# Expert tiles of the last stage taken in alternating groups of four: computed hidden layers and stored ones

**Profile.** One profiled execution on the slowest core, in us unless ns is written; L12 is line 12 of the kernel. 1 busy time (PEld: TensorE's weight loads), 2 busy tenths in 40 slices (PEclk: granted clock), 3 DMA queues, 4 the chain that ended last, 5 costly groups with the idle time before them and its releaser, 6 DMA issues.

```text
span 1752.6 us, 29057 instructions
## 1 busy us (share of the span) xinstructions
PE 1668.2 (95%) x11329; PEld 1462.6 (83%) x11329; DVE 1345.5 (77%) x2740; ACT 706.1 (40%) x1090; POOL 608.7 (35%) x386
## 2 busy tenths in 40 slices
PE   7998888999899999999999999999999999999997
PEld 5876338987788889999998999999999998777885
DVE  5564864458399998999936668888888888888776
ACT  4112662214433334788853333333333333333333
POOL 0000001000146676323342235565566655442110
PEclk9999989999999999999999999999999999999998
DMA  6320001004233345464769788999999999999994
GB/s 235 96 88 21 1 1 51 4 3 156 68 94 115 115 136 157 148 244 183 274 262 341 249 271 315 375 343 344 365 344 363 350 348 312 385 389 347 328 320 150
DMA packets 126744, 380.88 MB, mean 217 GB/s; under 512 B 11920, under 2 KB 52240, under 8 KB 125584
## 3 DMA queue, kind: packets, MB, share of 16 engines
q1 hardware_dynamic: 80096, 207.80, 33.5%
q0 software_dynamic: 37728, 159.40, 24.8%
q10 hardware_dynamic: 8784, 11.83, 1.9%
HBM read 339.92 MB, written 39.06 MB: 216 GB/s over the span
## 4 chain that ended last, share of the span: by engine, by line
PE 52%; DVE 4%; DMA 4%; issue 0%; ACT 0%; POOL 0%; SPq 0%; DVEq 0%; ACTq 0%; POOLq 0%
PE ps L202 16%; PE ps L203 16%; PE ps L204 16%; PE ps L2089 4%; DMA mixed<-hidden_ahead 3%; DVE gated_cols L1985 1%; DMA gates<-gate_matrix 1%; DVE wout_raw L1985 1%; DVE wout_raw L1988 1%; DVE v_lo L2038 0%; DVE h L2008 0%; DVE h L2055 0%; DVE h L2062 0%; DVE hidden L2034 0%; POOL u_lo L1852 0%
## 5 line engine op out<-in xcount | busy, mean ns | idle before, releaser
L202 PE MATMUL ps<-v_hi,a_hi 128*128 128x512 f32 x768 | 299.7, 390 | 7.4 <-DVE a_lo L2041 5.2
L204 PE MATMUL ps<-v_hi,a_lo 128*128 128x512 f32 x768 | 298.9, 389 | 0.0
L203 PE MATMUL ps<-v_lo,a_hi 128*128 128x512 f32 x768 | 298.8, 389 | 0.0
L1869 POOL DMA_INDIRECT v_selected<-in_v,expert_index x128 | 183.7, 1435 | 296.3 <-DVE h L2008 282.7
L202 PE MATMUL ps<-xn_hi,u_hi 128*128 128x384 f32 (+1 forms) x800 | 274.4, 343 | 9.0 <-DMA sub_keys<-in_keys_t 3.6
L203 PE MATMUL ps<-xn_lo,u_hi 128*128 128x384 f32 (+1 forms) x800 | 271.7, 340 | 0.0
L204 PE MATMUL ps<-xn_hi,u_lo 128*128 128x384 f32 (+1 forms) x800 | 271.5, 339 | 0.0
L2038 DVE TENSOR_TENSOR v_lo<-wout_raw,v_hi 128x1024 fp32r<-128x1024 f32 x128 | 156.6, 1223 | 102.4 <-ACT v_hi L1954 101.6
L1860 POOL DMA_INDIRECT u_selected<-in_u_rows,expert_index x128 | 182.0, 1422 | 139.1 <-DVE hidden_selected L1995 112.5
L1954 ACT ACTIVATE v_hi<-wout_raw 128x1024 fp32r<-128x1024 f32 x128 | 135.0, 1054 | 134.3 <-PE ps L204 134.3
L1947 ACT ACTIVATE hidden<-ps 128x384 f32<-128x384 f32 x68 | 33.4, 491 | 360.8 <-PE ps L204 360.8
(11 more groups left out here) (308 smaller groups left out, 3122.4 us busy)
## 6 DMA issues: line engine op xcount, KB each, us to landing
wq_raw<-in_u_t SPq DMA_DIRECT2D x128, 512.0 KB
wout_raw<-in_v SPq DMA_DIRECT2D x128, 512.0 KB
gate_matrix<-gate_stage POOLq DMA_DIRECT2D x6, 4096.0 KB, 14.2
gates<-gate_matrix SPq DMA_DIRECT2D x32, 768.0 KB, 8.3
win_raw<-in_win_t SPq DMA_DIRECT2D x26, 512.0 KB
mixed<-hidden_ahead SPq DMA_DIRECT2D x60, 192.0 KB
wq_raw<-in_wq_t SPq DMA_DIRECT2D x16, 512.0 KB
hidden_ahead<-hidden_route ACTq DMA_DIRECT2D x30, 192.0 KB, 2.1
```

The costliest lines, as they stand in the source:

```text
L202: nc.tensor.matmul(out, w_hi, m_hi, start=first, stop=False)
L203: nc.tensor.matmul(out, w_hi, m_lo, start=False, stop=False)
L204: return nc.tensor.matmul(out, w_lo, m_hi, start=False, stop=last)
L1869: pool.indirect_dma_start(v_sel[:, k % GB, :], None, v_rows, bass.IndirectOffsetOnAxis(S.expert[:, k:k + 1], 0)).then_inc(s_vsel[k % GB], 16)
```

**Timings so far.**

| | before |
|---|---|
| median of three runs | 1758.01 us (1754.56 to 1759.83) |
| the profiled execution: its time, its span | 1754.38 us, 1752.6 us |
| TensorE matmul (PE) busy | 1668.2 us, 95% |
| VectorE (DVE) busy | 1345.5 us, 77% |
| ScalarE (ACT) busy | 706.1 us, 40% |
| GpSimd (POOL) busy | 608.7 us, 35% |
| read from and written to HBM | 339.92 MB, 39.06 MB |
| share of TensorE in the chain that ended last | 52% |
| share of the loads of stored hidden values in it | 3% |

**Reference program.**

```python
def eval_block(args):                  # blocks of 128 tokens
    xc, ec, gc = args                  # tokens, expert indices, gates
    u = u_tab[ec]
    act = jax.nn.gelu(jnp.einsum('cd,chkd->chk', xc, u), approximate=False)
    return jnp.einsum('chk,chkd->cd', act * gc, v_tab[ec])
...
h = h + peer_ffn(rms_norm(h, norm_ffn[layer]), ...)
return rms_norm(h, norm_final)
```

**Change tried.** The tiles get a new order, in 32 groups of four: groups 0 and 1 computed, then a stored group and a computed one in turn, the last group computed. That is 68 computed and 60 stored tiles as before. Each engine asks the order for the kind of tile n and for its number among its kind. The steps of the fourth block keep their 1.6 and 0.75 a tile and so spread over the whole loop.

```diff
+        order = []
+        for g in range(NKEY // GN):
+            late = g == 0 or g % 2 == 1 or g == NKEY // GN - 1
+            count = sum(kind == late for kind, _ in order)
+            order += [(late, count + i) for i in range(GN)]
+        stashed = [n for n in range(NKEY) if not order[n][0]]
+
         def tile_of(n):
-            return NAHEAD + n if n < NLATE else n - NLATE
+            late, k = order[n]
+            return NAHEAD + k if late else k
+
+        def late_before(n):
+            return sum(late for late, _ in order[:n])
...
         def steps_before(n):
-            if n <= NLATE:
-                return n * 8 // 5
-            return min(NLATE * 8 // 5 + (n - NLATE) * 3 // 4, NSEL + LAG)
+            f = late_before(n)
+            return min(f * 8 // 5 + (n - f) * 3 // 4, NSEL + LAG)
...
             def load_hidden(n):
-                m = n - NLATE
+                m = order[n][1]
                 if m >= HR:
-                    sp.wait_ge(s_gated, n - HR + 1)
+                    sp.wait_ge(s_gated, stashed[m - HR] + 1)
                 sp.dma_start(ahead[:, m % HR, :], dram["hidden"][m]).then_inc(s_back[m % HR], 16)
...
-                load_u(NMID + UR + n)
+                if order[n][0]:
+                    load_u(NMID + UR + order[n][1])
                 if n + VR - 1 < NKEY:
                     load_v(n + VR - 1)
-                if NLATE <= n + 2 < NKEY:
+                if n + 2 < NKEY and not order[n + 2][0]:
                     load_hidden(n + 2)
...
             for n in range(NKEY):
-                if n < NLATE:
-                    act.wait_ge(s_h, NMID + n + 1)
+                late, k = order[n]
+                if late:
+                    act.wait_ge(s_h, NMID + k + 1)
...
-                    act.activation(act_g[:, n % 2, :], S.ps[:, (NMID + n) % 2, 0:TD], ACT.Gelu).then_inc(s_gelu, 1)
-                    split_u(NMID + n + 2)
+                    act.activation(act_g[:, n % 2, :], S.ps[:, (NMID + k) % 2, 0:TD], ACT.Gelu).then_inc(s_gelu, 1)
+                    split_u(NMID + k + 2)
...
             for n in range(NKEY):
-                if n < NLATE:
-                    hidden(NMID + n)
+                if order[n][0]:
+                    hidden(NMID + order[n][1])
                 if n:
                     outputs(n - 1)
```

More of the change, by code:

```diff
@@ L2017, in _ @@
                 p = n % 2
-                if n < NLATE:
-                    split_u(NMID + n + 1)
+                late, m = order[n]
+                if late:
+                    split_u(NMID + m + 1)
                 some = range(steps_before(n), steps_before(n + 1))
@@ L2023, in _ @@
                         dot(i)
-                if n < NLATE:
-                    dve.wait_ge(s_gelu, NMID + n + 1)
+                if late:
+                    dve.wait_ge(s_gelu, NMID + m + 1)
                     hidden = act_g[:, p, :]
                 else:
-                    m = n - NLATE
                     dve.wait_ge(s_alo, n - 1)
```

**Forecast.** The prediction took TensorE to bound the last stage, its work unchanged by the order. 15 us of idle time at 15 seams minus 5 us given back made it 10 us slower: 1768 us, range 1751 to 1788 us.

**After the run.**

| | before | after |
|---|---|---|
| median of six runs each | 1755.08 us (1750.39 to 1759.83) | 1766.07 us (1763.75 to 1771.48) |
| the profiled execution: its time, its span | 1754.38 us, 1752.6 us | 1767.44 us, 1765.6 us |
| TensorE matmul busy | 1668.2 us, 95% | 1675.9 us, 95% |
| VectorE busy | 1345.5 us | 1345.2 us |
| first to last matmul of the second layers | 930.92 to 1739.87 us, 809.0 us | 930.60 to 1752.93 us, 822.3 us |

The account below looks back on a forecast made before the run.

Parts of the forecast that it names:

- The sum: Last stage: 15 us of idle TensorE at the new seams, minus 5 us given back, so 10 us slower.
- 5 us of idle time among the stored tiles given back: TensorE, stored tiles: spread out, transfers have computed tiles between them, which can give back about 5 us.
- 1.0 us lost at each of 15 seams: TensorE, computed-to-stored seams: estimated 1.0 us idle at each of 15, less where gathers have ended; 15 us.
- the wait view's 5.2 us: TensorE among the stored tiles before the change: idle 5.2 us for low halves of the gated hidden values.
- 0.22 us: Computed tile before the change: low half ready 0.22 us after the previous tile's second layer ended; nothing covers that at seams.
- 1 us of lateness: New seams: ScalarE still splits U first, so the end that the third stored tile's transfer awaits comes about 1 us later.
- The third stored tile's values would come late at the new seams: Load issued after the last computed tile's low half of V, behind gates: 12.4 us to the gating product, against 12.24 us cover.
- The other side: Stored values land in time, VectorE's two-tile lead covers seams: 1751 us; chance of faster by over 0.3% was 0.17.

**Why the forecast of a slower kernel was right.**

**The main cause.** TensorE bounds the loop in both orders. The change adds 15 places at which a computed tile is followed by a stored one. There the low half of the hidden values, ready 4.11 us after the start of its tile's Gelu, is covered by one second layer alone: its start and the next one's lie 4.46 us apart, and it has 4.08 us of work. That costs 0.38 us each time, and since VectorE's work for the next tile stands behind that low half, 0.45 to 0.50 us more at 8 of the 15, together 9.5 us of the 11.0 us by which the median rose. It is shown by undoing it: with ScalarE's 1.05 us split of U moved behind the operands that the second layer waits for, at these 15 tiles and nowhere else, these gaps were gone but for 1.2 us, and the new order took 1758.03 us against 1758.1 us for the kernel before (ratio 0.9996, and 1.0063 without the move). The kernel before has one such seam, where no U is left to split, and lost nothing at its last computed tile or its first stored one.

**The sum: 5 us of idle time among the stored tiles given back, 1.0 us lost at each of 15 seams.** It came out, 10 us forecast and 11.0 us measured (1766.07 - 1755.08 us). By starts of matmuls the loss is 16.7 us after, 1.1 us a seam, against 6.7 us before; the wait view's 5.2 us was 1.5 us short, as the modelled ends of matmuls hide part of each gap. But the 1.0 us was an estimate for a seam as a whole, not a sum of its parts, and single seams lost between 0.38 and 3.3 us: 0.38 us at every one (0.22 us had been read from the trace before, with the split of U as 1 us of lateness for the third tile's transfer), 0.45 to 0.50 us more at 8, and 0.2 to 2.92 us more at 5. That these average 1.1 us is in part luck.

**The third stored tile's values would come late at the new seams.** Right in kind, mis-sized in spread: that was at 5 of 15 seams, and cost 0.2 to 2.92 us each, 7.1 us together, and none of it fell behind 1510 us. So late loads cost as much in the new order as in the old (6.7 us): the forecast's reason for the 5 us given back, that computed tiles between the stored ones would give the transfers room, failed, and the sum held because it had charged the late loads to the seams as well. Their cause is the place of the load in its queue's program. Issued first in its turn, ahead of the gates, U and V and of the wait that V's load stands behind, it cost no gap in the new order, which then took as long as the kernel before (ratio 1.0000); in the old order the loss fell from 6.7 to 2.3 us and the kernel went from 1758.1 to 1749.62 us. Whether the place behind the gates or that wait did the harm was not separated.

**What was not foreseen.** The gaps at the first stored tile: where the last computed tile carried two steps of the fourth block, VectorE's two weighted sums (2.67 us) stand between its low half and the next tile's gating product. That reading is from the trace; moving U's split, with the weighted sums left where they were, ended six of the eight gaps, so it is the 1 us of lateness and the 2.67 us together.

**The other side,** that VectorE's two tiles of lead would cover the seams and the 5 us come back, failed because there is no lead at a computed tile: VectorE waits there for Gelu, which waits for the first layer just ended.

**What the new order itself is worth.** With U's split moved at the seams and the stored values loaded first it took 1749.09 us, and the old order with the earlier load 1749.62 us: a difference that can't be told from none. The Trainium skill says under "Optimization Strategy" of "Perfetto Trace Analysis" that a kernel whose most-contended engine changes over time may gain from interleaving its regimes. Here the engine did not change: TensorE ran nearly without gaps in the computed stretch and lost 6.7 us in about 260 us of the stored one, so there was little to even out, and the runs show a loss of 0.63% from the interleaving alone. The same page of the Trainium skill states under "Tensor Engine Instruction (MATMUL, LD_WEIGHTS)" that the profiler estimates the end of a matmul. The trace agrees: starts lie 0.227 us apart while each matmul is shown as 0.39 us, and a gap listed as 0.21 us of idle time cost 0.38 us.

**What to carry to other kernels.**

Where two kinds of tiles alternate, look at the seam and not at the averages: find the chain from the last result of the one kind to the first operand of the next, with the handovers at both of its ends (here 4.11 us, and 4.46 us with them), and set it against the one piece of work that covers it (4.08 us). An operation on that chain's engine that only a later tile needs, here 1.05 us of ScalarE, belongs behind the ones that the next tile waits for. And before a load that comes late is cured by reordering the work, ask where it stands in its own queue: here moving one line took 8.5 us off, and the new order took nothing off.

**What the runs showed of the hardware.**

The loads of stored values, 192 KB each, took a median of 7.8 us from issue to landing after the change (930 to 1600 us), at most 13.1 us; with the load first in its turn still 7.5 us, at most 12.6 us. So the transfers became hardly faster; they were asked for earlier. In the new order with U's split moved and the stored values loaded first, the DMA engines were 95 to 101% busy, as the profile counts it, in every stretch of 50 us from 1050 to 1600 us, and TensorE still lost only 1.25 us in the whole loop: such a share alone starved nothing. One of these stretches (TensorE, its weight loads, VectorE, ScalarE, GpSimd busy; clock, DMA share, GB/s):

```profile
1250.00:1300.00 50.00, 50.00 (x243) 44.11 (x243) 45.80 (x60) 17.70 (x25) 30.41 (x21) 1.00 1.01 382
```
